# Attention with one fp32 product for probabilities times values, turned blocks evicted once by ScalarE or VectorE, and merge gates by Sigmoid

## The chip, the cores and the metric

The kernel runs on one core of a Trainium2 chip. The metric is device time in microseconds (us). The kernel before took 2310.82 us, the median of three runs (2308.23 to 2312.32). Engines: TensorE (PE in the profile, PEld its weight loads), VectorE (DVE), ScalarE (ACT), GpSimd (POOL), and SyncE (SP), which issues DMAs.

## What is computed

One hybrid decoder block on 1024 tokens of width 1024, all in float32. Two attention mixers run on the same normalised input. Their outputs are merged by sigmoid gates, projected, and followed by a mixture of experts. Cut to what this change touches:

```python
def masked_softmax(logits, mask):
    l = jnp.where(mask, logits, NEG); m = jnp.max(l, -1, keepdims=True)
    e = jnp.where(mask, jnp.exp(l - m), 0.0)
    return e / jnp.maximum(jnp.sum(e, -1, keepdims=True), 1e-30)
# NSA: 8 heads in 2 key-value groups; per 128-query tile three branches:
#   cmp (compressed keys), sel (selected blocks, causal), win (last 512 keys)
#   out = g0 * pc @ vc + g1 * ps @ vs + g2 * pw @ vw
# FoX: 8 heads, causal, with forget decay F added to the logits:  out = p @ v
g_merge_a, g_merge_b = jnp.split(jax.nn.sigmoid(mg), 2, axis=-1)
mixed = (g_merge_a * (y_a @ w_o_nsa) + g_merge_b * (y_b @ w_o_fox)) @ w_out
```

## The kernel before

The program is a row of blocks, each ended by a barrier of all engines: constants, input norm, gates, `fox`, `nsa`, `merge`, `project_out`, `route`, `experts`, `combine`. The change touches `fox`, `nsa` and `merge`.

**Attention.** `fox` handles its 8 heads as 4 pairs, `nsa` its 8 heads as 4 pairs in 2 groups. A pair is cut into units (`Unit`, L489): one head, one tile of 128 queries, one branch, `nk` keys. A fox pair has 16 units with `nk` from 128 to 1024. An nsa pair has 48: per head and tile one cmp unit (64 keys), one sel unit (128 to 1024) and one win unit (128 to 640). A unit's keys are cut into chunks of up to 512.

Each unit goes through these steps:

1. PE, `scores` (L548): q times keys into the PSUM tile S, as fp32r products with the high and low part of the keys (L554, L557; L556 adds the mask in fox).
2. DVE, `add_bias` (L636, instruction L646): adds the bias and takes the row minimum, from PSUM S to SBUF X. ACT, `exps` (L606, L611): exp with its row sum.
3. PE, `turn` (L560, L568): transposes X in 128-column blocks into the PSUM tile T, which has two slots of one chunk each.
4. ACT, `hi` (L614, L622): copies the chunk from T to `PTh`, rounded to fp32r. Then DVE, `lo` (L650, L657): reads T again, subtracts `PTh` and writes `PTl`. Only this subtraction frees the slot of T and makes the chunk ready for the product.
5. PE, `weigh` (L571): for each 128-key block two fp32r products (L579, L580). The stationary operand is the block of `PTh`, then of `PTl`; the moving one is `v`, 128 columns wide: 64 of the high part of the values beside 64 of the low part.
6. DVE, `combine` (L670, L680 or L683): scales the 128 columns and adds them into `y2`, which keeps both halves apart. POOL (`attend_pool`, L710) prepares the factors (L721, L727).

The order on each queue is written out. PE: `scores(n+2)`, `turn(n)`, `weigh(n-1)`. ACT: `exps(n+1)`, `hi(n)`. DVE: `add_bias(n+2)`, `lo(n)`, `invert(n)`, `combine(n-1)`. At the end of a pair `fold` (L704) adds the two halves of `y2`: one head on POOL in the middle of the pair (L735, ahead of the next `guard`), the other on DVE after the last `combine` (L697). Then PE turns y (L597) and DVE evicts two tiles of 512 columns into `yT` (L700). Before each pair, PE projects queries, keys and values; `values_act` and `values_dve` (L788, L792) write the high part of the values on ACT and then, from it, the low part on DVE. In fox PE waits for that before the first scores (L851), as they share the PSUM tile S.

**Merge.** 16 bodies (8 column blocks in two halves of the tokens, `over_columns`, L1149). In each, PE makes y times w_o (L1197, fp32) and the gate logits (L1204 to L1206, three fp32r products); it starts body n when body n-2 is used up. ACT splits the next weights (L1216, L1217) and takes exp of the negated logits (L1234, L1235). DVE runs a chain of 16 small steps for the adaLN row (L1266), the low part of the next weights (L1248), and then the gate: add 1 (L1274), reciprocal (L1275), and two products with PSUM (L1276, L1277). POOL adds the two (L1296). Between the halves both engines also split the other half of `hT` (L1222, L1254). The next block starts with the load of `w_out` (L1334).

Of the kernel before, what the change touches and what calls it, by code (L numbers as in the profile page):

```python
# [18 lines left out]
ALU = mybir.AluOpType  # L19
# [7 lines left out]
P = 128  # L27
S = 1024
# [453 lines left out]
CR_LO = 2  # L482
# [21 lines left out]

class AttentionBuffers:


    def __init__(self, nc, ctx, tag):
# [6 lines left out]
        self.PTh = [sb(f"{tag}_PTh{s}", [P, S], F32R) for s in range(2)]  # L515
        self.PTl = [sb(f"{tag}_PTl{s}", [P, S], F32R) for s in range(2)]
# [5 lines left out]
        self.y2 = sb(f"{tag}_y2", [P, NT, 2, P])  # L522
# [3 lines left out]
        self.hi_done, self.lo_done = sem(f"{tag}_hi_done"), sem(f"{tag}_lo_done")  # L526
        self.pv_done, self.sum_used = sem(f"{tag}_pv_done"), sem(f"{tag}_sum_used")
        self.inv_done, self.fac_ready = sem(f"{tag}_inv_done"), sem(f"{tag}_fac_ready")
        self.combined, self.folded = sem(f"{tag}_combined"), sem(f"{tag}_folded")
# [12 lines left out]
def attend_pe(pe, g, a, units, t, operands):  # L542
# [3 lines left out]
    u0, c0 = t * N, t * (C + Y_CHUNKS)  # L546
# [46 lines left out]
    pe.wait_ge(a.folded, t * 2 + 2)  # L593
    for half in range(2):
        pe.wait_ge(a.lo_done, c0 + C + half + 1)
# [5 lines left out]
def attend_act(act, a, units, t):  # L601
    N, C = len(units), n_chunks(units)
    before = [n_chunks(units[:n]) for n in range(N + 1)]
    u0, c0, h0 = t * N, t * (C + Y_CHUNKS), t * C
# [9 lines left out]
    def hi(n):  # L614
        u = units[n]
        act.wait_ge(a.pv_done, u0 + n + 1)
        for j, (lo, end) in enumerate(u.chunks):
            c = before[n] + j
            w = min(P, u.nk)
            cols = max(P, end - lo)  # L620
            act.wait_ge(a.turned, c0 + c + 1 + CR_TURN)
            act.activation(a.PTh[n % 2][0:w, lo:lo + cols], a.T[c % 2][0:w, 0:cols], ACT.Copy).then_inc(a.hi_done, 1)  # L622

    exps(0)
    for n in range(N):
        if n + 1 < N:
            exps(n + 1)
        hi(n)


def attend_dve(dve, a, units, t, bias_of, gated, yT):
    N, C = len(units), n_chunks(units)
    before = [n_chunks(units[:n]) for n in range(N + 1)]
    u0, c0, h0 = t * N, t * (C + Y_CHUNKS), t * C
# [15 lines left out]
    def lo(n):  # L650
        u = units[n]
        for j, (start, end) in enumerate(u.chunks):
            c = before[n] + j
            w = min(P, u.nk)
            cols = max(P, end - start)
            dve.wait_ge(a.hi_done, h0 + c + 1)
            dve.tensor_tensor(a.PTl[n % 2][0:w, start:start + cols], a.T[c % 2][0:w, 0:cols],  # L657
                              a.PTh[n % 2][0:w, start:start + cols].bitcast(F32), ALU.subtract
                              ).then_inc(a.lo_done, 1)

# [9 lines left out]
    def combine(n):  # L670
        u = units[n]
        y = a.y2[:, u.i, u.h, :]
# [15 lines left out]
    for n in range(N):  # L688
        if n + 2 < N:
            add_bias(n + 2)  # L690
        lo(n)
# [4 lines left out]
    dve.wait_ge(a.combined, u0 + N + CR_COMB)  # L696
    fold(dve, a, 1)  # L697
    for half in range(2):
        dve.wait_ge(a.turned, c0 + C + half + 1 + CR_TURN)
        dve.tensor_copy(yT[:, bass.ds(t, 1), half * 512:(half + 1) * 512], a.T[half][:, :].unsqueeze(1)  # L700
                        ).then_inc(a.lo_done, 1)


def fold(eng, a, h):  # L704

# [1561 lines left out]
```

## Time and profile before

| | |
|---|---|
| timed, median of 3 | 2310.82 us |
| the profiled execution | 2303.76 us, span 2301.8 us |
| busy PE / DVE / ACT / POOL | 1985.8 / 1464.0 / 1024.8 / 333.9 us |
| mean granted TensorE clock | 0.908 of 2.4 GHz |
| fox, four pairs | about 113 to 460 us of the span |
| nsa, four pairs | about 460 to 1040 us |
| merge | about 1040 to 1351 us |

A matmul's recorded duration holds its pipeline, so that back-to-back matmuls overlap: their cost is the distance of their starts. A float32 matmul stands in the records as two entries, an fp32r matmul as one.

### The profile page before, as it was taken

How to read it: one execution, taken by the hardware profiler on the slowest of the kernel's cores; microseconds unless marked ns; L12 is line 12 of the kernel's file. 1: busy time of each engine (PE TensorE's matmuls, PEld its weight loads, DVE VectorE, ACT ScalarE, POOL GpSimd, SP SyncE). 2: the span in 40 equal slices, each digit the busy share in tenths (PEclk: the TensorE clock that was granted, in tenths of full speed). 3: DMA queues.
4: the chain of work that ended last, by engine and by line, in shares of the span. 5: the costliest groups of instructions: out<-in, count | busy, mean ns of one | idle time of the engine just before them, and what ended most of it. 6: DMA issues, size and time to landing. Idle time of an engine off the chain costs nothing. (4 is left out here: it accounts for less than half of the span.)

```text
span 2301.8 us, 31928 instructions
## 1 busy us (share of the span) xinstructions
PE 1985.8 (86%) x9394; PEld 1486.8 (65%) x9394; DVE 1464.0 (64%) x2434; ACT 1024.8 (45%) x1511; POOL 333.9 (15%) x637
## 2 busy tenths in 40 slices
PE   1699999999999989899999979937999999999760
PEld 0366866866868658686666634426877777777550
DVE  5634634614747138587999963256888888888635
ACT  2223523414636036462121212205777777777534
POOL 0200000011212002120000001112222222222003
PEclk9799999997969969899999989968999999999885
DMA  8110110510000000105555551126999999999726
GB/s 268 35 40 19 46 27 18 182 28 10 1 10 1 2 10 2 28 0 137 137 138 137 146 203 55 55 92 240 397 398 398 398 399 399 399 398 382 292 82 228
DMA packets 236323, 358.92 MB, mean 156 GB/s; under 512 B 27201, under 2 KB 125513, under 8 KB 236113
## 3 DMA queue, kind: packets, MB, share of 16 engines
q1 hardware_dynamic: 222802, 308.18, 38.8%
q0 software_dynamic: 7200, 26.22, 3.1%
q10 hardware_dynamic: 6240, 23.60, 2.5%
q8 instruction: 32, 0.52, 0.1%
q14 instruction: 49, 0.40, 0.1%
HBM read 323.33 MB, written 34.64 MB: 156 GB/s over the span
## 5 line engine op out<-in xcount | busy, mean ns | idle before, releaser
L2044 DVE TENSOR_TENSOR w_lo<-room,w_hi 128x2048 fp32r<-128x2048 f32 x102 | 232.9, 2285 | 48.4 <-ACT w_hi L1942 48.4
L1942 ACT ACTIVATE w_hi<-room 128x2048 fp32r<-128x2048 f32 x102 | 194.9, 1913 | 25.4 <-DMA room<-in_w_exp_down_dram 20.8
L2044 DVE TENSOR_TENSOR w_lo<-wup,w_hi 128x2048 fp32r<-128x2048 f32 x68 | 155.5, 2291 | 55.2 <-ACT w_hi L1942 55.2
L1942 ACT ACTIVATE w_hi<-wup 128x2048 fp32r<-128x2048 f32 x68 | 129.9, 1916 | 98.1 <-DMA wup<-in_w_exp_up_dram 77.9
L579 PE MATMUL nsa_O<-nsa_v,nsa_PTh 128*128 128x128 f32 x528 | 142.6, 305 | 4.9 <-DVE nsa_PTl L657 4.3
L657 DVE TENSOR_TENSOR nsa_PTl<-nsa_T,nsa_PTh 128x512 fp32r<-128x512 f32 (+4 forms) x256 | 112.3, 459 | 51.7 <-ACT nsa_PTh L622 51.0
L622 ACT ACTIVATE nsa_PTh<-nsa_T 128x512 fp32r<-128x512 f32 (+4 forms) x256 | 98.8, 411 | 98.9 <-PE nsa_T L568 97.3
L1858 PE MATMUL GP<-w_hi,xT_hi 128*128 128x512 f32 x272 | 113.1, 416 | 33.3 <-DVE xT_lo L2037 33.3
L611 ACT ACTIVATE nsa_X<-nsa_X,nsa_low 128x64 f32<-128x64 f32 (+4 forms) x192 | 116.1, 605 | 52.7 <-DVE nsa_low L646 51.9
L580 PE MATMUL nsa_O<-nsa_v,nsa_PTl 128*128 128x128 f32 x528 | 137.4, 295 | 0.0
L1889 PE MATMUL YP<-w_hi,aT_hi 128*128 128x512 f32 x272 | 111.8, 411 | 17.7 <-DVE aT_lo L2055 17.7
L646 DVE CUSTOM_DVE_ANT_0 nsa_X<-nsa_S,room 128x64 f32<-128x64 f32 (+4 forms) x192 | 104.2, 543 | 29.7 <-PE nsa_S L557 13.0
L568 PE MATMUL nsa_T<-ident,nsa_X 128*128 128x128 f32 x592 | 117.6, 312 | 4.7 <-DVE nsa_PTl L657 4.1
L579 PEld LDWEIGHTS nsa_O<-nsa_v,nsa_PTh 128*128 128x128 f32 x528 | 113.0, 214 | 10.5 <-DVE nsa_PTl L657 8.5
L1362 PE MATMUL oM<-w_out_sb,mt 128*128 128x512 f32 x256 | 116.5, 615 | 2.2 <-DMA w_out_sb<-in_w_out_dram 1.5
L1828 POOL COPY idx<-ids 128x1 uint32 x34 | 50.1, 1473 | 446.3 <-PE TX L1848 413.0
L580 PEld LDWEIGHTS nsa_O<-nsa_v,nsa_PTl 128*128 128x128 f32 x528 | 112.3, 213 | 0.0
L1266 DVE SCALAR_TENSOR_TENSOR mod_ffn<-mg_wada,csilu,mod_ffn 128x128 f32 (+1 forms) x256 | 104.7, 409 | 10.0 <-DVE mod_ffn L1266 1.9
L1204 PE MATMUL mg_ps<-mg_h_hi,mg_w_hi 128*128 128x512 f32 x256 | 105.7, 413 | 4.6 <-DVE mg_h_lo L1254 4.6
L1859 PE MATMUL GP<-w_lo,xT_hi 128*128 128x512 f32 x272 | 109.3, 402 | 0.0
L1858 PE MATMUL UP<-w_hi,xT_hi 128*128 128x512 f32 x272 | 109.2, 401 | 0.0
L1860 PE MATMUL GP<-w_hi,xT_lo 128*128 128x512 f32 x272 | 109.0, 401 | 0.0
(361 smaller groups left out, 4907.2 us busy)
## 6 DMA issues: line engine op xcount, KB each, us to landing
wup<-in_w_exp_up_dram SPq DMA_DIRECT2D x34, 2048.0 KB, 10.6
room<-in_w_exp_down_dram SPq DMA_DIRECT2D x34, 2048.0 KB, 11.2
wgate<-in_w_exp_gate_dram SPq DMA_DIRECT2D x17, 2048.0 KB, 11.6
room<-in_w_exp_gate_dram SPq DMA_DIRECT2D x17, 2048.0 KB, 11.6
expert_rows<-mod_ffn ACTq DMA_DIRECT2D x34, 512.0 KB, 6.2
mg_wada<-in_w_ada_dram SPq DMA_DIRECT2D x32, 512.0 KB, 3.9
mix_wq<-in_w_in_dram SPq DMA_DIRECT2D x16, 512.0 KB, 4.2
expert_rows<-room SPq DMA_DIRECT2D x16, 512.0 KB, 6.9
```

Source lines behind the costliest of these rows:

```text
L568: last = pe.transpose(a.T[c % 2][:, b - lo:b - lo + P], a.X[n % 3][:, b:b + P], g.ident[:, :])
L579: pe.matmul(out, a.PTh[n % 2][0:w, b:b + P], v(b // P), start=(b == 0), stop=False)
L580: last = pe.matmul(out, a.PTl[n % 2][0:w, b:b + P], v(b // P), start=False, stop=(b + P >= u.nk))
L611: act.activation(x, x, ACT.Exp, bias=a.low[:, n % 4:n % 4 + 1], scale=-1.0, accum_out=a.rsum[:, n % 4:n % 4 + 1]).then_inc(a.probs, 1)
L657: dve.tensor_tensor(a.PTl[n % 2][0:w, start:start + cols], a.T[c % 2][0:w, 0:cols], a.PTh[n % 2][0:w, start:start + cols].bitcast(F32), AL ...
L1362: last = pe.matmul(M[s][:, cols], mt[s][:, k, :], w[:, k, cols], start=(k == 0), stop=(k == ND - 1))
L1858: pe.matmul(out, xT_hi[:, k, :], hi[:, cols], start=(k == 0), stop=False)
L1859: pe.matmul(out, xT_hi[:, k, :], lo[:, cols], start=False, stop=False)
L1860: last = pe.matmul(out, xT_lo[:, k, :], hi[:, cols], start=False, stop=(k == ND - 1))
L1889: pe.matmul(out, aT_hi[:, k, :], hi[:, cols], start=(k == 0), stop=False)
L1942: act.activation(w_hi[n][:, part], raw[:, part], ACT.Copy).then_inc(hi_done, 1)
L2044: dve.tensor_tensor(w_lo[n][:, part], raw[:, part], w_hi[n][:, part].bitcast(F32), ALU.subtract).then_inc(lo_done, 1)
```

## The change

- `weigh` makes one float32 product per 128-key block. The stationary operand is the turned block `PT` in float32; the moving one is `v`, now 64 columns in float32. `PTh` and `PTl` become `PT`; `v` and `vc` lose their low half.
- Each chunk of T is copied to `PT` once, by ACT or by DVE. `chunk_owners` fixes which one while the program is built, by a running sum of estimated loads. In an nsa pair ACT has 46 of the 64 chunks (20 of 512, 6 of 384, 6 of 256, 7 of 128, 7 of a cmp unit) and DVE 18 (2 of 512, 7 of 128, 9 of a cmp unit); in a fox pair ACT has 18 of 24 and DVE 6 (3 of 512, 2 of 384, 1 of 128). Each engine has its own counting semaphore, and PE waits on the owner's.
- `combine` works on 64 columns, directly into `y`; both `fold`s go. The last eviction of a pair is shared: ACT copies the first 512 columns, DVE the second.
- `values_act` and `values_dve` copy one half each, side by side. The low part of `vc` goes.
- In merge ACT takes Sigmoid of the logits; the add and the reciprocal on DVE go.

```diff
+def chunk_owners(units):
+    load = {A: 0.0, V: 0.0}
+    owners = []
+    for u in units:
+        load[A] += 0.83 * u.nk + 360
+        load[V] += 1.04 * u.nk + 600
+        for lo, hi in u.chunks:
+            cost = {A: 0.83 * (hi - lo) + 170, V: 1.04 * (hi - lo) + 160}
+            who = min((A, V), key=lambda e: load[e] + cost[e])
+            load[who] += cost[who]
+            owners.append(who)
+    return owners
...
+    def free_slot(c):
+        who = count.owner(c - 2)
+        pe.wait_ge(a.out[who], count.done(who, max(c - 1, 0)))
...
-            pe.wait_ge(a.lo_done, c0 + c + 1)
+            free_slot(c)
...
-        pe.wait_ge(a.lo_done, c0 + before[n + 1] + CR_LO)
+        for who in (A, V):
+            pe.wait_ge(a.out[who], count.done(who, before[n + 1]))
         pe.wait_ge(a.combined, u0 + n + CR_COMB - 1)
-        out = a.O[n % 2][:, 0:P]
+        out = a.O[n % 2][:, 0:HD]
         for b in range(0, u.nk, P):
             w = min(P, u.nk - b)
-            pe.matmul(out, a.PTh[n % 2][0:w, b:b + P], v(b // P), start=(b == 0), stop=False)
-            last = pe.matmul(out, a.PTl[n % 2][0:w, b:b + P], v(b // P), start=False, stop=(b + P >= u.nk))
+            last = pe.matmul(out, a.PT[n % 2][0:w, b:b + P], v(b // P), start=(b == 0), stop=(b + P >= u.nk))
...
-    pe.wait_ge(a.folded, t * 2 + 2)
+    pe.wait_ge(a.combined, u0 + N + CR_COMB)
...
+def evict(eng, who, copy, a, units, t, n):
+    ...
+    mine = [(j, chunk) for j, chunk in enumerate(u.chunks) if count.owner(first + j) == who]
+    if mine:
+        eng.wait_ge(a.pv_done, t * len(units) + n + 1)
+    for j, (lo, end) in mine:
+        c = first + j
+        w, cols = min(P, u.nk), max(P, end - lo)
+        eng.wait_ge(a.turned, c0 + c + 1 + CR_TURN)
+        copy(a.PT[n % 2][0:w, lo:lo + cols], a.T[c % 2][0:w, 0:cols]).then_inc(a.out[who], 1)
...
-        hi(n)
+        evict(act, A, copy, a, units, t, n)
+    act.wait_ge(a.turned, c0 + C + 1 + CR_TURN)
+    copy(yT[:, bass.ds(t, 1), 0:512], a.T[0][:, :].unsqueeze(1)).then_inc(a.out[A], 1)
...
-        lo(n)
+        evict(dve, V, dve.tensor_copy, a, units, t, n)
         invert(n)
...
-        if n == N // 2 + 3:
-            pool.wait_ge(a.combined, u0 + N // 2 + CR_COMB)
-            fold(pool, a, 0)
...
 def values_act(act, ps, v):
-    return act.activation(v[:, :, 0:HD], ps[:, :].rearrange("p (n e) -> p n e", e=HD), ACT.Copy)
+    return act.activation(v[:, 0:NT, :], ps[:, 0:V_HALF].rearrange("p (n e) -> p n e", e=HD), ACT.Copy)
 def values_dve(dve, ps, v):
-    return dve.tensor_tensor(v[:, :, HD:P], ps[:, :].rearrange("p (n e) -> p n e", e=HD),
-                             v[:, :, 0:HD].bitcast(F32), ALU.subtract)
+    return dve.tensor_copy(v[:, NT:2 * NT, :], ps[:, V_HALF:].rearrange("p (n e) -> p n e", e=HD))
...
-                dve.wait_ge(a.proj_a, t * 3 + 3)
+                dve.wait_ge(a.proj_done, t * 3 + 3)
                 values_dve(dve, a.S[0], v).then_inc(a.proj_d, 1)
...
-                dve.tensor_tensor(vc[:, HD:P], a.O[1][LOW, HD:P], vc[:, 0:HD].bitcast(F32), ALU.subtract
...
-              act.activation(e[s][:, 0, :], bank[s][0][:, :], ACT.Exp, scale=-1.0)
-              act.activation(e[s][:, 1, :], bank[s][1][:, :], ACT.Exp, scale=-1.0).then_inc(exped, 1)
+              act.activation(e[s][:, 0, :], bank[s][0][:, :], ACT.Sigmoid)
+              act.activation(e[s][:, 1, :], bank[s][1][:, :], ACT.Sigmoid).then_inc(gated, 1)
...
-                chain.link(dve.tensor_scalar_add(e[s][:, :, :], e[s][:, :, :], 1.0))
-                chain.link(dve.reciprocal(e[s][:, :, :], e[s][:, :, :]))
```

## Rows read from the trace of the kernel before

**Rows 1.** The page's first part: busy time and share of each engine.
```profile
PE   1985.8 (86%) x9394; PEld 1486.8 (65%) x9394; DVE 1464.0 (64%) x2434; ACT 1024.8 (45%) x1511; POOL 333.9 (15%) x637
```

**Rows 2.** Stretches: length, busy PE, PEld, DVE, ACT, POOL (instructions), granted clock, DMA.
```profile
160.00:197.00 37.00, 35.90 (x280) 33.62 (x280) 29.14 (x89) 25.44 (x57) 4.61 (x17) 1.00 0.26 72
538.00:632.00 94.00, 90.14 (x576) 79.77 (x576) 69.19 (x257) 59.36 (x163) 20.84 (x98) 0.84 0.03 7
...
503.90:511.00 7.10, 7.10 (x66) 7.10 (x64) 1.23 (x1) 1.02 (x1) 0.00 (x0) 1.00 0.54 109
...
544.00:548.00 4.00, 4.00 (x17) 3.42 (x15) 2.54 (x12) 1.82 (x8) 1.10 (x6) 0.50 0.00 0
...
596.00:600.00 4.00, 4.00 (x18) 3.39 (x17) 2.64 (x11) 2.17 (x8) 1.06 (x6) 0.58 0.00 0
...
1041.00:1337.00 296.00, 291.20 (x1024) 195.43 (x1024) 273.74 (x354) 54.55 (x79) 22.46 (x16) 0.98 0.53 137
```

**Rows 3.** Waits in nsa, 538 to 1040: us in total, times, longest.
```profile
PEld nsa_O L579 <- DVE nsa_PTl L657: 11.6, 25, 1.4
...
PEld nsa_T L568 <- DVE nsa_PTl L657: 8.5, 22, 0.9
```

**Rows 4.** Timeline in a fox pair (start, us, instruction), back-to-back products of `weigh`.
```profile
196.01 0.27 PE L579 MATMUL fox_O<-fox_v,fox_PTh 128*128 128x128 f32 x1
...
196.12 0.28 PE L580 MATMUL fox_O<-fox_v,fox_PTl 128*128 128x128 f32 x1
```

**Rows 5.** One line's float32 products with 63 moving columns: ns min/median/max, starts.
```profile
L989 PE MATMUL nsa_O<-room,cmp_w x64: 269/288/291, 503.9 to 510.9; 128*128 128x63 f32 x64
```

**Rows 6.** Groups, 1388 to 1396: float32 products with 36 moving columns.
```profile
L1376 PE MATMUL oL<-w_router,h2T 128*128 128x36 f32 x16 | 2.2, 296 | 0.8 <-ACT h2T L1415 0.8
```

**Rows 7.** Groups by shape in one nsa pair, 538 to 632: busy us, mean ns, idle before.
```profile
L657 DVE TENSOR_TENSOR nsa_PTl<-nsa_T,nsa_PTh 128x512 fp32r<-128x512 f32 x22 | 15.0, 689 | 9.6 <-ACT nsa_PTh L622 9.6
...
L657 DVE TENSOR_TENSOR nsa_PTl<-nsa_T,nsa_PTh 128x128 fp32r<-128x128 f32 x14 | 4.0, 283 | 0.1
...
L622 ACT ACTIVATE nsa_PTh<-nsa_T 128x512 fp32r<-128x512 f32 (+4 forms) x64 | 24.7, 412 | 24.6 <-PE nsa_T L568 24.1
```

**Rows 8.** Timeline in the middle of an nsa pair.
```profile
591.85 1.28 POOL L706 TENSOR_TENSOR nsa_y<-nsa_y 128x512 f32<-128x512 f32 x1
...
593.45 0.16 DVE L666 RECIPROCAL nsa_inv<-nsa_rmax 128x1 f32<-128x1 f32 x1 [0.96 <-POOL nsa_rmax L721]
...
594.79 0.33 PE L579 MATMUL nsa_O<-nsa_v,nsa_PTh 128*128 128x128 f32 x1 [1.09 <-DVE nsa_PTl L657]
```

**Rows 9.** Timeline at the start of a fox pair's units.
```profile
159.06 1.22 DVE L793 TENSOR_TENSOR fox_v<-fox_S,fox_v 128x1024 fp32r<-128x1024 f32 x1 [6.28 <-ACT fox_v L789]
...
160.42 0.32 PE L554 MATMUL fox_S<-fox_kh,fox_q 128*128 128x128 f32 x1 [2.45 <-DVE fox_v L793]
```

**Rows 10.** Timeline at a pair's end: fox, then ACT after an nsa pair.
```profile
197.27 0.69 DVE L706 TENSOR_TENSOR fox_y<-fox_y 128x512 f32<-128x512 f32 x1
198.09 1.96 PE L597 MATMUL fox_T<-ident,fox_y 128*128 128x128 f32 x8 [1.24 <-DVE fox_y L706]
...
647.52 1.02 ACT L761 ACTIVATE nsa_q<-nsa_S 64x1024 fp32r<-64x1024 f32 x1 [13.97 <-PE nsa_S L742]
```

**Rows 11.** Timeline of merge: its middle, then its end.
```profile
1198.27 0.80 PE L1204 MATMUL mg_ps<-mg_h_hi,mg_w_hi 128*128 128x512 f32 x1 [4.63 <-DVE mg_h_lo L1254]
...
1337.43 0.59 ACT L1235 ACTIVATE mg_e<-mg_ps 128x512 f32<-128x512 f32 x1
...
1341.94 6.55 DVE L1275 RECIPROCAL mg_e<-mg_e 128x1024 f32<-128x1024 f32 x1
...
1350.01 1.26 POOL L1296 TENSOR_TENSOR room<-mg_e 128x512 f32 x1 [14.41 <-DVE mg_e L1277]
1351.57 0.37 SPq L1334 DMA_DIRECT2D w_out_sb<-in_w_out_dram  x1
```

**Rows 12.** Table loads of ACT, grouped over the whole span.
```profile
L761 ACT ACT_TABLE_LOAD x4 | 5.1, 1283 | 4.6 <-PEq L328 4.6
```

More of the change, by code:

```diff
@@ L481 @@
 CR_TURN = 6
-CR_LO = 2
+CR_OUT = 2
 CR_PV = 2
@@ L502, in n_chunks, with __init__, owner, done @@
     return sum(len(u.chunks) for u in units)
+A, V = "act", "dve"
+Y_OWNERS = (A, V)
+def chunk_owners(units):
[10 more added lines that the diff above has]
+    return owners
+class ChunkCount:
+    def __init__(self, units, t):
+        self.owners = [*chunk_owners(units), *Y_OWNERS]
+        self.base = {e: t * self.owners.count(e) for e in (A, V)}
+    def owner(self, c):
+        return self.owners[c]
+    def done(self, who, chunks):
+        return self.base[who] + (self.owners[:chunks].count(who) + CR_OUT)
 class AttentionBuffers:
@@ L514, in __init__ @@
         self.X = [sb(f"{tag}_X{s}", [P, S]) for s in range(3)]
-        self.PTh = [sb(f"{tag}_PTh{s}", [P, S], F32R) for s in range(2)]
-        self.PTl = [sb(f"{tag}_PTl{s}", [P, S], F32R) for s in range(2)]
+        self.PT = [sb(f"{tag}_PT{s}", [P, S]) for s in range(2)]
         self.low = sb(f"{tag}_low", [P, 4])
@@ L545, in attend_pe @@
     before = [n_chunks(units[:n]) for n in range(N + 1)]
-    u0, c0 = t * N, t * (C + Y_CHUNKS)
+    count = ChunkCount(units, t)
+    u0 = t * N
+    def free_slot(c):
+        who = count.owner(c - 2)
+        pe.wait_ge(a.out[who], count.done(who, max(c - 1, 0)))
     def scores(n):
@@ L591, in attend_pe @@
     weigh(N - 1)
-    pe.wait_ge(a.folded, t * 2 + 2)
+    pe.wait_ge(a.combined, u0 + N + CR_COMB)
     for half in range(2):
-        pe.wait_ge(a.lo_done, c0 + C + half + 1)
+        free_slot(C + half)
         for i in range(4):
@@ L598, in attend_pe, with attend_act, copy @@
         last.then_inc(a.turned, 1)
-def attend_act(act, a, units, t):
+def evict(eng, who, copy, a, units, t, n):
+    u = units[n]
+    count = ChunkCount(units, t)
+    first, c0 = n_chunks(units[:n]), t * (n_chunks(units) + Y_CHUNKS)
+    mine = [(j, chunk) for j, chunk in enumerate(u.chunks) if count.owner(first + j) == who]
[6 more added lines that the diff above has]
+        copy(a.PT[n % 2][0:w, lo:lo + cols], a.T[c % 2][0:w, 0:cols]).then_inc(a.out[who], 1)
+def attend_act(act, a, units, t, yT):
     N, C = len(units), n_chunks(units)
-    before = [n_chunks(units[:n]) for n in range(N + 1)]
-    u0, c0, h0 = t * N, t * (C + Y_CHUNKS), t * C
+    u0, c0 = t * N, t * (C + Y_CHUNKS)
+    def copy(out, in_):
+        return act.activation(out, in_, ACT.Copy)
     def exps(n):
@@ L612, in exps @@
                        accum_out=a.rsum[:, n % 4:n % 4 + 1]).then_inc(a.probs, 1)
[L614 to L622, printed above, removed]
     exps(0)
@@ L648, in add_bias @@
                                  accum_out=a.low[:, n % 4:n % 4 + 1]).then_inc(a.score_read, 1)
[L650 to L659, printed above, removed]
     def invert(n):
@@ L695, in attend_dve @@
     combine(N - 1)
[L696 to L704, printed above, removed]
-    eng.tensor_tensor(a.y[:, :, h * HD:(h + 1) * HD], a.y2[:, :, h, 0:HD], a.y2[:, :, h, HD:P], ALU.add
-                      ).then_inc(a.folded, 1)
+    dve.wait_ge(a.turned, c0 + C + 2 + CR_TURN)
+    dve.tensor_copy(yT[:, bass.ds(t, 1), 512:S], a.T[1][:, :].unsqueeze(1)).then_inc(a.out[V], 1)
 def attend_pool(pool, a, units, t, gate_of):
@@ L863, in _ @@
                 values_act(act, a.S[0], v).then_inc(a.proj_a, 1)
-                attend_act(act, a, units, t)
+                attend_act(act, a, units, t, yT)
         @block.gpsimd
@@ L880, in _ @@
             dve.sem_inc(a.score_read, CR_SCORE)
-            dve.sem_inc(a.lo_done, CR_LO)
+            for who in (A, V):
+                dve.sem_inc(a.out[who], CR_OUT)
             dve.sem_inc(a.combined, CR_COMB)
@@ L1033, in _ @@
                     queries_act(act, a.S[1], q).then_inc(a.proj_a, 1)
-                    attend_act(act, a, units, t)
+                    attend_act(act, a, units, t, yT)
         @block.gpsimd
@@ L1069, in _ @@
             dve.sem_inc(a.score_read, CR_SCORE)
-            dve.sem_inc(a.lo_done, CR_LO)
+            for who in (A, V):
+                dve.sem_inc(a.out[who], CR_OUT)
             dve.sem_inc(a.combined, CR_COMB)
@@ L1271, in body @@
                     split_h(1)
[L1272 to L1275 removed]
+                dve.wait_ge(gated, n + 1)
                 dve.tensor_tensor(e[s][:, 0, :], e[s][:, 0, :], bank[s][2][:, :], ALU.mult)
```

34 lines of the change are left out of this document (17 added, 17 removed).

## The prediction

> **What bounds the kernel now.** I read the page first: PE is busy for 86% of the span, DVE for 64% [rows 1]. A share over the whole span says little, so the busy times by stretch come next. In a fox pair's units PE is busy for 35.90 of 37 us at the full clock of 2.4 GHz. In the first nsa pair's units it is busy for 90.14 of 94 us, but the mean clock is 0.84: about a third of that stretch runs at 1.2 GHz, as the row from 544 to 548 shows, with 17 PE instructions in 4 us and no idle time. DVE is busy for 69.19 us in the same 94, ACT for 59.36 [rows 2]. So attention is bound by PE, with DVE close behind it. The waits then show what PE waits for in nsa: its weight loads stood 11.6 us ahead of the product and 8.5 us ahead of the transposes, both times for the subtraction that writes `PTl` [rows 3]. In merge PE is busy for 291.20 of 296 us while DVE is at 273.74, so DVE almost fills the time and is late wherever PE stops.
>
> The profiled execution took 2303.76 us, with a span of 2301.8 us. The sum below is made against it and then taken off the timed median of 2310.82 us, which is 7 us longer; I carry the difference over whole.
>
> **The product on PE.** Removed: two fp32r products per 128-key block, 528 blocks in nsa, 288 in fox, and 64 in the cmp units. They start 0.11 us apart, so a block costs 0.22 us [rows 4]. Added: one float32 product of 64 columns, which makes two entries. The nearest rows are the float32 products with 63 moving columns: 64 entries, their starts spread over 510.9 - 503.9 = 7.0 us, so 0.111 us for one and 0.222 us for a block [rows 5]. With 36 columns an entry is no cheaper: (2.2 - 0.28) / 15 = 0.128 us, in a stretch that was partly at a lower clock [rows 6]. So the moving columns don't set the price at this size, and this part comes out at 0. The ends are the 0.128 us (0.03 us more on each of 816 blocks, 26 us) and the cheaper product of the rivals.
>
> The Trainium skill, "FP8 and Floating Point Precision", section "TensorE Precision Notes", says that true fp32 takes four passes through the array. By that rule alone 64 columns would need 256 cycles, 0.107 us at 2.4 GHz, half of what the row shows. The same skill's "TensorE: Matmul & The Clock Gate", section "LDWEIGHTS (loading the stationary operand)", has the load go by the columns of the stationary operand; with that rule the trace agrees, since 36 and 63 moving columns cost alike.
>
> **The evictions.** In an nsa pair DVE now subtracts on 64 chunks, 0.689 us for one of 512 columns, 15.0 us for the 22 of that size; ACT copies the same 64 in 24.7 us [rows 7]. Afterwards DVE has 18 chunks. At 0.69 us for 2 of 512 and 0.283 us for 16 small ones [rows 7] that is 5.9 us, against some 29 us before. `combine` on 64 columns in place of 128 is shorter by some 0.07 us; the slope is that of the subtractions, (689 - 283) / 384 = 1.06 ns for a column. DVE falls from 69 to about 43 us of a pair. ACT goes from 24.7 to about 21 us of copies, as it keeps 46 chunks. Neither is then the limit; PE is. A turned chunk is ready one DVE instruction earlier (0.28 to 0.69 us), and its slot of T is free earlier too.
>
> What that gives to PE is bounded below by the one stall that surely goes: in the middle of a pair POOL's `fold` takes 1.28 us, the next row sum waits behind it, DVE waits 0.96 us for that, and PE 1.09 us for DVE [rows 8]. Four times, 4.4 us. It is bounded above by all idle time of the weight loads, 94 - 79.77 = 14 us a pair, 57 us. I take four fifths of the waits named for the subtraction, 0.8 x 20.1 = **16 us** for nsa, fold stall included, since these rows name the operation that goes. In fox PE is idle for 1.1 us of each 37 [rows 2]; I take half of 4.4, **2 us**. PE's `weigh` gets one more wait instruction. Queued behind it are the products and the next scores; both counts it waits for are reached earlier than the old one, so I put it at 0, with up to 0.05 us for each of 256 units (13 us) as the other end.
>
> **The clock.** After the stall in mid-pair the clock fell to 0.58 for 4 us [rows 2], 1.7 us of work lost. Some such falls go with the stalls: **3 us**, ends 0 and 15 us (the 94 us pair loses about 15 us to 1.2 GHz, four pairs 60, of which I allow a quarter). The long stretch at 1.2 GHz at a pair's start follows a gap for the queries that the change leaves alone, so I leave it too.
>
> **The values.** In fox PE stands still for 2.45 us between projection and first scores, while ACT copies for about 1.0 us and DVE then subtracts for 1.22 us [rows 9]. Afterwards both copy half, side by side: 0.69 us for the longer (512 columns), and 0.2 us of signals. 2.45 - 0.9 = 1.55 us, four times, **6.2 us**. In nsa the 7 us of compression products [rows 5] run in that time already: 0.
>
> **The pair's end.** DVE's `fold` runs 0.69 us from 197.27, and PE starts to turn y at 198.09 [rows 10]. Without it PE starts some 0.8 us earlier, 0.85 us with the shorter `combine`; eight pairs, **6.8 us**. ACT's new copy stands ahead of its 6 us of bias tables, which now begin after the last transposes instead of beside the last units. Behind them waits the copy of the next queries, which stood idle for 13.97 us [rows 10]; the delay of about 6 us stays inside that. Without that cover it would cost 6 us in each of three pairs.
>
> **Merge.** In the last body ACT is done with the exponentials at 1338.02. DVE, behind its chain of small steps, starts the reciprocal of 6.55 us only at 1341.94; POOL adds at 1350.01, and the load of `w_out` is issued at 1351.57 [rows 11]. DVE runs without a gap here, so with 7.2 us (the reciprocal and the add) gone from the body before, its small steps end near 1334 and it waits for ACT. Then: 1338.02, two products 1.3 us, 0.1 us, POOL 1.26 us, and 0.3 us to the load, which makes 1341.1. **10.4 us**, all of it on the path, because the next block's first large product waits for that load. In the middle of merge PE waits 4.63 us for the split of `hT` [rows 11]. DVE came to it 2.2 us after ACT's weights were ready, held up by the reciprocals; then it is on time: **2.2 us**. In the other bodies PE didn't wait, so the 7.2 us a body are free time of DVE and worth nothing. A Sigmoid needs its own table: the trace has loads of 1.283 us, once in each of fox's four rounds [rows 12]. One for each round of merge's loops would lie in ACT's idle time; in the last body it could cost 1.3 us. I count 0.
>
> "ScalarE: Activation LUTs" of the Trainium skill, section "Table sets: the hidden batching unit", prices a switch of sets at about 2.66 us with its drain. By that the last body would give 2.7 us less.
>
> **Sum.** 16 + 2 + 3 + 6.2 + 6.8 + 10.4 + 2.2 = 46.6 us. 2303.76 - 46.6 = 2257.2 for a profiled execution, and 2310.8 - 46.6 = **2264 us** timed.
>
> **Rivals.**
>
> *Only the edges gain.* The waits on the subtraction turn into waits for ACT, which keeps 46 of 64 chunks and does each behind the next unit's exp. For it: ACT's copies already waited 24.1 us for the transposes, a sign of latency, not load. Against it: the chain is shorter by a whole instruction. Then only 6.2 + 6.8 + 10.4 + 2.2 = 25.6 us are left: 2285 us. Chance 0.2.
>
> *The product is cheaper.* If moving columns did set the price, 64 float32 columns would cost half of the 0.22 us: 816 x 0.11 = 90 us less, 2174 us, or some 2200 us if ACT then holds PE up. The four-pass rule above gives this. The rows with 63 and 36 columns speak against it. Chance 0.05.
>
> *The clock stays down, and the kernel is slower.* PE spends a third of an nsa pair at 1.2 GHz although it isn't idle there [rows 2]. If the new product brought such a stretch of 25 us into the second head of the four nsa pairs and into both heads of the four fox pairs, 12 stretches, that would be 300 us at half speed, 150 us lost: about 2410 us. The case turns the result from 93 us more at 1.2 GHz on, since half of that is the 46.6 us. Against it: the 7.1 us of products with 63 columns kept the full clock [rows 2]. Chance 0.07.
>
> *More than expected.* The clock recovers earlier in the nsa pairs, or more of the 57 us of idle weight loads goes: 2235 us or less. Chance 0.08.
>
> *It does next to nothing,* because a dearer product (26 us) or the added waits (13 us) eat the rest. Chance 0.03.
>
> **Numbers.** The forecast itself has 0.57, with its own range from 2240 to 2280 us. The range from 2230 to 2292 us adds the first rival and leaves out about 0.18. A change of 0.2%, 4.6 us, is what a measurement of this kernel can tell from none. Faster: 0.57 + 0.2 + 0.05 + 0.08 = 0.90. Same: 0.03. Slower: 0.07.
>
> **What the next profile would show.** The groups of the new product: starts 0.111 us apart for each entry at full clock; 0.055 us would be the cheaper product. DVE near 43 us and ACT near 57 us in an nsa pair. Weight loads that wait for evictions for less than 5 us over nsa. The gap ahead of fox's first scores near 0.9 us, PE turning y 0.1 us after the last `combine`. In merge, some 7 us of idle DVE in each body, and the load of `w_out` issued some 4 us after PE's last product. Idle weight loads that name ACT's copies would mean the first rival; more slices at 0.5 in nsa without idle PE, the slow one.

## The result and the profile after

The kernel after takes 2214.68 us (median of four runs, 2206.98 to 2233.36), the kernel before 2309.53 beside it: ratio 0.9606, 95% interval 0.9537 to 0.9676. A second set of six runs gave 2227.23 us against 2308.64, ratio 0.9622 (0.9584 to 0.9659). So the change takes off 87 to 91 us. I had forecast 46.6. The direction was right; the time lies below the range.

The page's first part says where work went. PE's instructions are as many as before [rows 1], its busy time is 62 us lower, and DVE's is 246 us lower:

```profile
PE   1923.6 (87%) x9394; PEld 1451.3 (66%) x9394; DVE 1217.7 (55%) x2128; ACT 1003.6 (46%) x1429; POOL 322.8 (15%) x629
```

The stretches that answer [rows 2]: one fox pair's units, one nsa pair's, and merge. Then the whole of fox from the first scores to the last pair's end (length, busy PE, PEld, DVE, ACT, POOL with instructions, granted clock, DMA). After:

```profile
158.00:193.00 35.00, 34.82 (x280) 33.11 (x279) 20.17 (x70) 21.42 (x50) 3.32 (x16) 1.00 0.28 76
511.00:593.00 82.00, 81.83 (x570) 74.02 (x569) 47.94 (x209) 50.26 (x142) 18.96 (x96) 0.90 0.03 8
965.00:1254.00 289.00, 284.64 (x1024) 192.47 (x1024) 168.92 (x334) 62.37 (x84) 22.17 (x16) 1.00 0.54 141
...
158.00:435.00 277.00, 271.33 (x1728) 217.68 (x1727) 108.63 (x305) 112.10 (x228) 13.17 (x64) 0.99 0.22 67
```

Before, the same views of stretches that I had not read for the forecast: the whole of fox, and two short ones in it.

```profile
160.00:460.00 300.00, 284.27 (x1728) 225.28 (x1728) 151.28 (x386) 122.58 (x248) 18.33 (x68) 0.95 0.20 61
...
248.50:251.90 3.40, 3.40 (x16) 3.01 (x14) 2.26 (x10) 2.15 (x7) 0.62 (x3) 0.50 1.20 311
...
286.10:289.50 3.40, 3.40 (x8) 1.85 (x7) 1.38 (x2) 0.00 (x0) 0.00 (x0) 0.51 0.00 0
```

The number to read is the clock. Before, fox has a mean of 0.95: it falls to 1.2 GHz behind a gap, at 248.5 behind the wait for the values and at 286.1 behind the one for the fold. I call such a stretch at 1.2 GHz a fall. After, the mean is 0.99; one fall of 3.4 us is left, in the third pair, behind a wait of 0.96 us. The first nsa pair's units run at 0.90 where they ran at 0.84 [rows 2]; this second figure says less, as all four pairs ran at 0.79 to 0.91 before, at 0.90 in this profile and at 0.82 to 0.90 in a second profile of the same kernel. PE is busy in nearly all of each stretch in both kernels, so a busy share alone does not show this.

The waits of PE over nsa, after (us in total, times, longest), answer [rows 3]:

```profile
PEld nsa_O L619 <- ACT nsa_PT L661: 0.9, 4, 0.2
...
PEld nsa_T L607 <- ACT nsa_PT L661: 0.6, 4, 0.2
```

20.1 us of waits for the subtraction have become 1.5 us of waits for the copy. The operations by shape in an nsa pair, which answer [rows 7], then the product in the timeline of a fox pair, for [rows 4, 5]:

```profile
L661 ACT ACTIVATE nsa_PT<-nsa_T 128x512 f32<-128x512 f32 x20 | 11.6, 592 | 5.7 <-PE nsa_T L607 5.7
...
L653 DVE COPY nsa_PT<-nsa_T 128x512 f32<-128x512 f32 x2 | 1.4, 688 | 0.4 <-PE nsa_T L607 0.4
```

```profile
189.75 3.18 PE L619 MATMUL fox_O<-fox_v,fox_PT 128*128 128x64 f32 x27
```

27 entries take 3.18 us; less the 0.28 us of the last, that is 0.1115 us an entry, two entries a block: 0.223 us.

The edges, after: the first scores of a fox pair (for [rows 9]), the turning of y (for [rows 10]), the middle of merge and its end (for [rows 11]).

```profile
157.72 0.32 PE L593 MATMUL fox_S<-fox_kh,fox_q 128*128 128x128 f32 x1 [0.96 <-DVE fox_v L821]
...
193.31 1.09 PE L636 MATMUL fox_T<-ident,fox_y 128*128 128x128 f32 x8 [0.38 <-DVE fox_y L718]
...
1118.82 0.50 PE L1234 MATMUL mg_ps<-mg_h_hi,mg_w_hi 128*128 128x512 f32 x1 [2.75 <-DVE mg_h_lo L1284]
...
1257.03 1.26 POOL L1323 TENSOR_TENSOR room<-mg_e 128x512 f32 x1 [13.31 <-DVE mg_e L1304]
...
1258.59 0.37 SPq L1361 DMA_DIRECT2D w_out_sb<-in_w_out_dram  x1
```

The waits that I named as signs came out close to the forecast: 0.96 us for 0.9 in fox, and the load of `w_out` is issued 4.3 us after PE's last product, which ended at 1254.3. In merge's middle 1.9 us of the 2.2 went. The busy times named for an nsa pair missed: DVE 48 us for 43, ACT 50 for 57. So each gap shrank as worked out, and yet the gain was twice the sum. The experiments look for the rest.

### The profile page after: what moved, and what is told of

The parts are those of the page before. It is cut to its first block and busy times, and to the rows that moved or that the text cites. A ratio compares the mean times of both kernels' runs of the same rounds, so it can differ in the third digit from the quotient of the medians.

```text
span 2205.2 us, 31188 instructions
## 1 busy us (share of the span) xinstructions
PE 1923.6 (87%) x9394; PEld 1451.3 (66%) x9394; DVE 1217.7 (55%) x2128; ACT 1003.6 (46%) x1429; POOL 322.8 (15%) x629
## 5 line engine op out<-in xcount | busy, mean ns | idle before, releaser
L619 PE MATMUL nsa_O<-nsa_v,nsa_PT 128*128 128x64 f32 x1056 | 139.6, 279 | 0.0
L619 PEld LDWEIGHTS nsa_O<-nsa_v,nsa_PT 128*128 128x128 f32 x1056 | 137.2, 203 | 2.0 <-issue 0.8
L607 PE MATMUL nsa_T<-ident,nsa_X 128*128 128x128 f32 x592 | 109.1, 296 | 0.7
L1917 PE MATMUL YP<-w_lo,aT_hi 128*128 128x512 f32 x272 | 108.6, 399 | 0.0
L1918 PE MATMUL YP<-w_hi,aT_lo 128*128 128x512 f32 x272 | 108.3, 398 | 0.0
L661 ACT ACTIVATE nsa_PT<-nsa_T 128x512 f32<-128x512 f32 (+4 forms) x184 | 80.4, 452 | 59.7 <-PE nsa_T L607 58.8
L1887 PE MATMUL UP<-w_hi,xT_lo 128*128 128x512 f32 x272 | 106.7, 392 | 0.0
```

What stands on the lines that cost most here:

```text
L619: last = pe.matmul(out, a.PT[n % 2][0:w, b:b + P], v(b // P), start=(b == 0), stop=(b + P >= u.nk))
L1887: last = pe.matmul(out, xT_lo[:, k, :], hi[:, cols], start=False, stop=(k == ND - 1))
L1917: pe.matmul(out, aT_hi[:, k, :], lo[:, cols], start=False, stop=False)
L1918: last = pe.matmul(out, aT_lo[:, k, :], hi[:, cols], start=False, stop=(k == KD - 1))
```

## The experiments

All were timed in five rounds beside the kernel before, in three sets with medians of 2310.95, 2308.64 and 2308.32 us for it, so runs of different sets are best compared by their ratios. In one table, the difference being (1 - ratio) x 2310 us:

| kernel | median us | ratio (95%) | below before |
|---|---|---|---|
| product alone | 2308.82 | 0.9990 (0.9975 to 1.0006) | 2 |
| product, values | 2300.68 | 0.9957 (0.9939 to 0.9975) | 10 |
| product, no folds | 2274.22 | 0.9863 (0.9836 to 0.9891) | 32 |
| product, values, no folds | 2266.21 | 0.9805 (0.9776 to 0.9834) | 45 |
| all of attention | 2244.57 | 0.9706 (0.9680 to 0.9732) | 68 |
| merge alone | 2294.94 | 0.9944 (0.9925 to 0.9964) | 13 |
| after, second set | 2227.23 | 0.9622 (0.9584 to 0.9659) | 87 |
| after, two fp32r products | 2222.45 | 0.9617 (0.9591 to 0.9643) | 88 |
| after, edges back | 2250.45 | 0.9744 (0.9720 to 0.9768) | 59 |
| after, gap half filled | 2227.62 | 0.9652 (0.9626 to 0.9679) | 80 |
| after, gap filled | 2197.42 | 0.9513 (0.9489 to 0.9537) | 113 |
| after, more gaps filled | 2196.06 | 0.9512 (0.9482 to 0.9541) | 113 |

**The product, from both sides.** First the kernel before with the new product alone:

```diff
-        out = a.O[n % 2][:, 0:P]
+        out = a.O[n % 2][:, 0:HD]
-            pe.matmul(out, a.PTh[n % 2][0:w, b:b + P], v(b // P), start=(b == 0), stop=False)
-            last = pe.matmul(out, a.PTl[n % 2][0:w, b:b + P], v(b // P), start=False, stop=(b + P >= u.nk))
+            last = pe.matmul(out, a.PTh[n % 2][0:w, b:b + P], v(b // P), start=(b == 0), stop=(b + P >= u.nk))
```

> The kernel before with one float32 product of 64 columns per block; both evictions of every chunk, both folds, the values one after the other and the old merge gates stay (the low parts it computes are zero and are not used). Theory 1, the chain: the long falls of the clock in nsa and the short ones in fox follow stalls of TensorE, and these go with the second eviction; then this edit alone gives little, 2295 to 2310 us, with some 40 us at 1.2 GHz in fox and 150 to 170 in nsa as before. Theory 2, the product itself: two fp32r products of 128 columns bring the clock down where one float32 product of 64 does not; then this edit brings most of the gain nobody priced, 2250 to 2265 us, with under 100 us at 1.2 GHz in nsa. Theory 3, the edges (fold, serial values): as theory 1 here, 2295 to 2310 us.

Then the kernel after with the old pair of products:

```diff
-            last = pe.matmul(out, a.PT[n % 2][0:w, b:b + P], v(b // P), start=(b == 0), stop=(b + P >= u.nk))
+            pe.matmul(out, a.PT[n % 2][0:w, b:b + P], v(b // P), start=(b == 0), stop=False)
+            last = pe.matmul(out, a.PT[n % 2][0:w, b:b + P], v(b // P), start=False, stop=(b + P >= u.nk))
```

> The kernel after, with PT and v in fp32r and two products of 128 moving columns per block, both with the same block of PT (the low part of the probabilities is left out and the row sums are doubled, so that only its accuracy changes). Single evictions, edges and merge stay as after. Theories 1 and 3: as after within 5 us, 2210 to 2225 us, as two such products cost the 0.22 us of one float32 product. Theory 2: the clock falls as before, 40 to 60 us slower, 2255 to 2275 us.

The one is 2 us below before, with an interval that holds 1.0. The other is at 0.9617 where after is at 0.9622. Theory 2 falls: the product neither costs nor gives time that these intervals could show, and it doesn't move the clock. The fox stretch of the product-alone kernel still has the 0.95 of before:

```profile
160.00:458.00 298.00, 283.24 (x1728) 226.08 (x1728) 150.80 (x385) 123.13 (x248) 18.84 (x68) 0.95 0.20 62
```

**The edges.** On top of the product: no folds and the values side by side. Without the folds `combine` writes 64 columns in place of 128 as well (DVE is busy for 66 us of an nsa pair, not 70), so what is called folds below is both.

```diff
-        y = a.y2[:, u.i, u.h, :]
+        y = a.y[:, u.i, u.h * HD:(u.h + 1) * HD]
...
-    fold(dve, a, 1)
...
-            fold(pool, a, 0)
...
+    return dve.tensor_copy(v[:, NT:2 * NT, 0:HD], ps[:, 512:].rearrange("p (n e) -> p n e", e=HD))
```

> The kernel with the product alone changed, and without the two folds and with the values copied side by side; still two evictions of every chunk, the last tiles of y both on VectorE, the old merge gates. Theory 1: the edges give their own 13 us (6.2 for the values, 6.8 for the pair's end) and some 5 us for the fold in mid-pair, 2280 to 2295 us. Theory 2: 2235 to 2250 us, as it adds 15 us to the product's gain. Theory 3: the falls of the clock go here: fox falls from 44 to under 20 us at 1.2 GHz and nsa from 168 to under 100, 2235 to 2260 us.

It gave 45 us, 43 more than the product alone. That is above the 15 to 30 of theory 1 and short of the 50 to 75 of theory 3, which had both stages lose their falls; only fox did. Fox, and one nsa pair's units:

```profile
158.00:438.00 280.00, 272.63 (x1726) 217.03 (x1725) 141.83 (x381) 120.61 (x248) 13.29 (x64) 1.00 0.22 66
...
628.00:721.00 93.00, 91.14 (x572) 80.89 (x573) 65.96 (x256) 55.11 (x160) 19.14 (x96) 0.83 0.02 6
```

Fox has no fall left, and its stretch is 18 us shorter than with the product alone (280 against 298). In nsa a fall of 34 us stands at the start of each pair; gone are the stall in mid-pair and what followed it. The falls can be counted in the two profiles, over fox and nsa: those behind the waits for the queries last 113 us with the product alone and 136 without the edges; all others 92 and 20 us. At 0.4 us lost for each (worked out below) the 72 us less are worth some 29 us; the longer falls at the pairs' starts took some 9 back in this execution. Two more runs split the 43 us, each with one of the two edits.

> The kernel with the product alone changed, and without the two folds (combine writes 64 columns straight into y); the values still one after the other, two evictions of every chunk, the old merge gates. With the values side by side as well, the set before gave 43 us. If the folds cost only their own gaps: 6.8 us for the pair's end and 5 for the mid-pair, 12 us below before, 2295 to 2299 us. If the clock falls behind them: in the product-alone run it fell behind every fold at a fox pair's end (3.4 to 6.8 us) and in three of four mid-pairs of nsa (3.4 to 20.5 us), together some 50 us with the pair ends of nsa; at 0.4 us lost for each (an nsa pair of 90.1 us with 32 us at 1.2 GHz takes 83.2 us with 17) that is 20 us more, 32 us below before, 2275 to 2282 us.

> The kernel with the product alone changed, and with the values copied side by side; the folds stay. Own gap only: 6.2 us, 2302 to 2305 us. With the falls of 3.4 us behind each of fox's four gaps: 4 x 3.4 x 0.4 = 5.5 us more, 12 us below before, 2295 to 2299 us. If the two kinds of gap only matter together, this run is under 6 us below before and the one without folds under 20.

Without the folds it is 32 us below before, which is the forecast with the clock in it (32), not the one without (12). The values give 10 us (12 forecast), with an interval from 6 to 14, which does not tell the forecast with the clock in it (12) from the one without (6.2). 30 and 8 us over the product alone make 38, near the 43 of both. What a fold does in the middle of an nsa pair is seen in the run that keeps the folds, as a wait and the stretches around it:

```profile
579.54 0.66 PE L579 MATMUL nsa_O<-nsa_v,nsa_PTh 128*128 128x64 f32 x4 [1.08 <-DVE nsa_PTl L656]
```

```profile
570.00:579.00 9.00, 8.31 (x61) 6.98 (x60) 6.54 (x32) 4.94 (x20) 3.86 (x14) 1.00 0.01 3
580.50:601.00 20.50, 20.50 (x84) 18.02 (x82) 11.35 (x40) 8.75 (x26) 3.24 (x16) 0.50 0.01 2
601.00:610.00 9.00, 9.00 (x72) 8.37 (x72) 7.59 (x26) 6.01 (x16) 1.68 (x9) 1.00 0.00 1
```

A stall of 1.08 us stands ahead of 20.5 us at 1.2 GHz, in which PE is never idle. I had priced the stall. In this profile the same stall was followed by 20.5 us in the third pair too and by 6.8 us in the other two; with the product alone by 3.4, 6.8, none and 20.5 us; in the kernel before by 3.4 and 6.8 us and twice by none.

Last, the edges put back into the kernel after:

```diff
+    fold(dve, a, 1)
...
+            fold(pool, a, 0)
...
+    eng.tensor_tensor(a.spare[h][:, :, :], y, y, ALU.add).then_inc(a.folded, 1)
...
+    return dve.tensor_tensor(v[:, :, :], ps, v[:, :, :], ALU.min)
```

> The kernel after, with before's edges put back as extra work: VectorE adds one head of y onto itself into a spare tile behind the last combine and TensorE waits for it, GpSimd does so for the other head in mid-pair ahead of its next row sum, and the values pass through both engines one after the other (the results are unchanged). Single evictions, the product and merge stay as after. If the edges cost only their own gaps (6.2 + 6.8 + 4.4 us): 17 us slower than after, 2225 to 2240 us. If the clock falls behind such gaps: the seven falls of 3.4 to 6.8 us in fox come back (in the profile at 1.2 GHz some 30 us in fox's units and pair ends) and some in nsa, 35 to 50 us slower than after, 2245 to 2270 us.

28 us slower than after (0.9744 against 0.9622), between the 17 and the 35 to 50 of the two forecasts; the median itself, 2250.45 us, lies in the range given for the second. The profiles confirm the clock's part, but less of it: from fox's first scores to merge's first product this kernel took 846 us and after, in the profile of the same set, 827 us. Of these 19 us some 10 are the clock (24 us more at 1.2 GHz, at 0.4 us each), which leaves 9 for the gaps, not 17. The rest of the 28 us lies outside attention and stays unassigned. Of the falls in fox those behind the values came back in three pairs, with 3.4 to 6.8 us each; behind the fold the first three pair ends kept the full clock, though TensorE waited there for 1.10 us. The first pair's end, then the wait and the fall at the second pair's start:

```profile
197.22 1.09 PE L638 MATMUL fox_T<-ident,fox_y 128*128 128x128 f32 x8 [1.10 <-DVE fox_spare L744]
...
242.52 0.47 PE L595 MATMUL fox_S<-fox_kh,fox_q 128*128 128x128 f32 x1 [2.45 <-DVE fox_v L834]
```

```profile
242.40:249.20 6.80, 6.68 (x27) 6.10 (x27) 2.75 (x12) 3.21 (x10) 0.82 (x4) 0.50 0.92 230
```

**The single evictions.** All of attention, with the old merge gates:

```diff
-              act.activation(e[s][:, 0, :], bank[s][0][:, :], ACT.Sigmoid)
-              act.activation(e[s][:, 1, :], bank[s][1][:, :], ACT.Sigmoid).then_inc(gated, 1)
+              act.activation(e[s][:, 0, :], bank[s][0][:, :], ACT.Exp, scale=-1.0)
+              act.activation(e[s][:, 1, :], bank[s][1][:, :], ACT.Exp, scale=-1.0).then_inc(exped, 1)
...
+                chain.link(dve.tensor_scalar_add(e[s][:, :, :], e[s][:, :, :], 1.0))
+                chain.link(dve.reciprocal(e[s][:, :, :], e[s][:, :, :]))
```

> The whole change in attention, with the old merge gates (exp, add, reciprocal). All theories: 2230 to 2240 us, if merge gives what I forecast (12.6 us) or a little more. Theory 1: this run is 45 to 60 us below the one with product and edges; theories 2 and 3: under 25 us below it.

At 2244.57 us it is above the 2230 to 2240 that I gave for it. It is 23 us below the kernel with product and edges (68 against 45): under 25, as for theories 2 and 3, not the 45 to 60 of theory 1. An nsa pair with a fall of nearly the same length at its start (31 us within the pair against 32) shows the evictions' own share:

```profile
625.00:715.00 90.00, 89.12 (x572) 80.55 (x572) 48.81 (x211) 50.18 (x142) 18.96 (x96) 0.83 0.02 6
```

90 us against the 93 of the pair from 628 above, at the same clock of 0.83: 3 us a pair, 12 in nsa. In that pair of 93 us PE's weight loads waited 3.6 us for the subtraction, in this one 0.4 us for the copy. The longest of PE's own waits in the pair of 93 us stood near its end:

```profile
716.76 0.92 PE L567 MATMUL nsa_T<-ident,nsa_X 128*128 128x128 f32 x5 [0.75 <-DVE nsa_PTl L655]
```

A fox pair's units went from 36.8 to 35.6 us, 5 in all. That is 17 of the 23 us (the fox figures are the times from first scores to the turning of y, in pairs without a fall). The other two nsa pairs of this run took 83 us at 0.90, as their falls lasted 17 us. The run without folds has such short falls in two pairs as well, with the old evictions, so I do not put them down to the evictions; the rest of the 23 us stays unassigned.

**Merge alone.**

> The kernel before with the change in merge alone (Sigmoid on ScalarE; no add, no reciprocal). My forecast had 12.6 us for it. In the profiles so far the stretch from merge's first product to the first product with w_out is 323.3 us before, 321.9 with the old gates behind the new attention, and 306.4 after: if that is merge's own, 15 to 17 us, 2292 to 2297 us. If the 30 us between the attention-only run and the kernel after all came from merge, 2278 to 2283 us.

13 us, as forecast (12.6). From the attention-only run to the first result of after it was 30 us, 17 more than that; most of the 17 was not merge's, as the second set of after, at 2227, is only 17 us from that run in all (19 by the ratios).

**After, once more.**

> The kernel after itself, beside the others of this set. 2205 to 2225 us. The profiles so far have nsa pairs with 17 us at 1.2 GHz at their start and others, in the same code, with 31 to 34 us; if that differs from execution to execution, this run's profile may show either.

At 2227.23 us it lies just above the range. Its six times run from 2208 to 2233 us, and its profile shows both kinds of pair start. The first scores of the first pair with the wait for the queries ahead of them; then two stretches of that pair, and two of the last: the stop of TensorE for the queries, then the fall.

```profile
516.08 0.41 PE L593 MATMUL nsa_S<-cmp_kh,nsa_q 128*128 128x64 f32 x1 [4.71 <-DVE nsa_q L793]
```

```profile
511.00:514.00 3.00, 0.37 (x1) 0.00 (x0) 0.51 (x1) 2.04 (x2) 0.00 (x0) 1.00 0.00 0
514.00:548.00 34.00, 31.92 (x128) 28.16 (x128) 15.72 (x67) 13.88 (x45) 5.75 (x29) 0.50 0.06 16
895.60:899.70 4.10, 0.00 (x0) 0.00 (x0) 1.99 (x2) 2.04 (x2) 0.00 (x0) 1.00 0.00 0
899.70:917.00 17.30, 16.71 (x66) 14.44 (x67) 7.74 (x40) 8.53 (x31) 3.77 (x19) 0.51 0.36 91
```

The code and the gap (4.7 us) are the same; the fall lasts 34 or 17 us. The first profile of after (2206.98 us) had 17 us in all four pairs, this one in two, and a pair costs 90 or 83 us by it. This spread of up to 28 us can account for medians of after that differ by 13 us; the mean clock of an execution goes with its time (0.938 at 2206.98 us, 0.922 at 2233.36 us).

**The gap ahead of a pair, filled.** The forecast had left the long fall at a pair's start alone. Five float32 products that nobody reads go into the wait for the queries:

```diff
                     project_columns(pe, a, 1, w.q, hT)
+                    for _ in range(5):
+                        pe.matmul(a.O[0][:, :], g.ident[:, :], hT[:, 0, 0:512], start=True, stop=True)
```

> The kernel after, with five float32 products of 512 moving columns (4.4 us) behind each nsa pair's projection of the queries; nothing reads them. TensorE stands still there for 4.7 us and then runs at 1.2 GHz for 17 us, in each of four pairs. If idle time of TensorE brings the clock down: no fall behind the projection, 8.5 us less in each pair, 25 to 34 us faster than after, 2180 to 2195 us. If the clock is taken down for the work TensorE does (a limit on its power, the small units, a change of the kind of product): the fall comes anyway and this run is 0 to 10 us slower than after, 2210 to 2230 us.

2197.42 us; by the ratios (0.9513 against 0.9606 and 0.9622) 21 to 25 us faster than after, at or below the low end of the 25 to 34 forecast. The products in the gap, the pair's first scores, and the pair's units:

```profile
606.60 4.45 PE L1033 MATMUL nsa_O<-hT,ident 128*128 128x512 f32 x10
611.47 0.29 PE L593 MATMUL nsa_S<-cmp_kh,nsa_q 128*128 128x64 f32 x1 [0.42 <-DVE nsa_q L793]
```

```profile
611.00:688.00 77.00, 75.65 (x573) 68.68 (x572) 48.16 (x211) 49.80 (x142) 18.95 (x96) 1.00 0.03 7
```

In the profiled execution (2192.21 us) all four pairs run at 1.00 and take 76.7 us. So the fall followed the idle time, not the work: more work in its place took it away. Against the 83.2 us with a fall of 17, a microsecond at 1.2 GHz cost 6.5 / 17 = 0.38 us; against 90.1 with 32 it cost 0.42. In fox a pair of after took 35.6 us without a fall and 37.2 with one of 3.4 us, 0.46 each.

Two of the five products, so that 3.0 us stay idle:

> The kernel after, with two of the five extra products behind each nsa pair's projection of the queries: TensorE then stands still for some 2.9 us in place of 4.7. If any gap of that size still brings the clock down for as long: 2207 to 2230 us, as after. If the time at 1.2 GHz goes down with the gap: 2195 to 2212 us. With all five it was 2197 and no fall.

```profile
516.11 0.29 PE L593 MATMUL nsa_S<-cmp_kh,nsa_q 128*128 128x64 f32 x1 [2.99 <-DVE nsa_q L798]
```

```profile
517.40:548.00 30.60, 30.43 (x123) 26.93 (x123) 13.51 (x62) 13.61 (x45) 5.80 (x29) 0.50 0.06 17
```

2227.62 us, as the second set of after; by the ratios (0.9652 against 0.9622) 7 us slower, with intervals that overlap. A gap of 3.0 us brings falls of 17 to 31 us as one of 4.7 us brings 17 to 34. Taking a third of the gap away bought nothing that shows.

More of attention's gaps filled (one product behind fox's values, three and two around the compression, five behind the queries as before; a gap of 3.3 us between the two groups stays, and a fall of 6.8 us with it):

> The kernel after, with the five extra products behind each projection of the queries, one behind fox's projection of the values (a gap of 1.0 us), and three and two around the small products of the compression (gaps of 2.6 and 1.6 us, twice each). The falls of 3.4 us in fox and of 6.8 to 10.2 us at the two group starts should go too: 27 us of fall at 0.4 are 11 us less than with the five alone; fox's product may delay its first scores by 0.1 us. 2183 to 2192 us. If the falls there come from something else than idle time: 2195 to 2199 us.

2196.06 us, no better than the five alone; I had forecast 2183 to 2192. Fox did go to 1.00 throughout; it had done so with its gaps of 1 us unfilled in two other profiles (product and edges; after with two fp32r products), so this alone does not show what filling them did. And in its profile the first nsa pair fell for 27 us:

```profile
489.00:508.00 19.00, 18.79 (x44) 7.93 (x42) 2.44 (x3) 7.45 (x5) 0.00 (x0) 1.00 0.00 0
508.00:511.50 3.50, 2.93 (x18) 2.44 (x19) 1.85 (x13) 2.13 (x11) 1.00 (x5) 0.99 0.54 150
511.50:538.80 27.30, 27.30 (x112) 24.13 (x111) 12.10 (x54) 11.56 (x35) 4.74 (x24) 0.50 0.01 1
```

No single wait there was longer than 0.42 us. The small first units, with PE busy for 2.93 of 3.5 us, were enough this once; the other three pairs did the same and kept 1.00. So idle time ahead brings the clock down, but it is not the only thing that can, and what decides is open. It can be more frequent than one profile shows: the fastest of this kernel's six executions took 2185 us at a mean clock of 0.952, the profiled one 2194 us at 0.944, the others had 0.941 to 0.945.

## Why the prediction was wrong, by its steps

- **Product, 0 us: right.** 0.223 us a block, and 2 us less alone, with an interval that holds 0. The rival of a cheaper product fell with it, and so did the slow one.
- **Evictions, 16 + 2 us: the mechanism right, the size somewhat low.** Without the fold stall (4.4), which the experiments count with the folds, I had 13.6 us; the runs show 23, of which 17 are traced to shorter units. The 3 us by which every nsa pair got shorter include a tail I left out: near a pair's end, where nothing else is left to run, PE waited 0.75 us for the subtraction, and that counts in full. DVE has 48 us in a pair, not 43, and ACT 50, not 57 (my own terms, 59.4 - 24.7 + 21, give 56): recorded durations overlap, and some 4 us of ACT's bias tables stood inside the old stretch (the first began at 627.57), which I did not see.
- **Clock, 3 us: the step that failed.** It was read from nsa alone, where one fall of 4 us behind the mid-pair stall was priced, and set at 3 of at most 15 us. Fox stood for me as "35.90 of 37 us at the full clock", because that stretch ended before the pair's end. Seven falls of 3.4 us and more stood behind its gaps, at every pair's end and every start but the first. Values and folds together gave 43 us where I had 6.2 + 6.8 + 4.4 = 17.4, and 3 for the clock. The 26 us between them match the some 29 us by which falls got fewer in those two profiles; by the medians' intervals (8 us either way) the match is rough, and 3 us of it are the fold in the middle of a fox pair. From the kernel before to after, falls other than those behind the queries went from 82 us to 20 and 31 in the two profiles, some 20 to 25 us at 0.4 each, where the forecast had 3. The 26 us are the largest part of the 41 to 44 that the forecast missed; the extra of the evictions (9) is next, and 6 to 10 us are what the whole change gives beyond the sum of its parts (2 + 43 + 23 + 13 = 81), within the intervals' width.
- **The pair's start, left alone: right that it stays, wrong as a fixed cost.** The fall there lasts 17, 27 or 34 us from one pair to the next before, 17 or 34 after, so a single profile can make the change look better or worse by some 7 us a pair.
- **Values, 6.2 us: right for the gap** (2.45 to 0.96 us); 8 us over the product alone. The clock's part in that is within the noise, and the shorter gap was itself followed by a fall of 3.4 us in one or two of fox's pairs.
- **Pair end, 6.8 us: right for the gap** (1.24 to 0.38 us), short by the falls. The fold in the middle of a fox pair I did not price at all; with it a pair's units took 37.6 us, without it (and with the narrower `combine`) 36.8, 0.8 us in each of four.
- **Merge, 12.6 us: right.** 13 alone. At the end the gap ahead of the next block went from 15.34 to 4.94 us (10.4 forecast, 10.4 seen), in the middle from 4.63 to 2.75 (1.9 for 2.2). The tables cost nothing on the path, as counted: merge has six loads of 1.283 us, none in its last body.
- **Rivals.** "More than expected" is the one that came, at a chance of 0.08. (The four cases outside the range have chances of 0.23 together; that the range leaves out only 0.18 takes some of them as falling inside it, and the text does not say which.) Its reason, a clock that recovers earlier and fewer idle weight loads, was the right kind; I had all the rows to see it in, had I asked for the clock of the stretches behind each gap that the change closes.

The Trainium skill, "TensorE: Matmul & The Clock Gate", section "Terms", takes half of the throttled time as the loss when the clock is halved. The runs here show less, 0.38 to 0.46 of it. The same page's section "A second HAM failure mode: psum-queue depth-cycling" tells of a kernel in which frequent short pauses of TensorE between groups of products made its clock swing; the single stall of 1.08 us ahead of 20.5 us at 1.2 GHz resembles it. The 2.66 us for a switch of tables that the prediction takes from "ScalarE: Activation LUTs" of the Trainium skill stand in that page's section "What ACT_TABLE_LOAD costs", drain included. The trace of after shows less: in merge a load starts at 988.30 us, right behind the instruction before it, and the next instruction starts at 989.60.

## What to carry to other kernels

A gap of TensorE costs its own length and then what the clock loses behind it; for the edges closed here the second was the larger when they were taken out (some 26 us against 17) and about the same when they were put back (10 against 9). For every gap that a change opens or closes, read the granted clock of the stretch behind it before you write down its price. A wait that can't be removed can be filled: products into an unused bank took 21 to 25 us off the kernel after when they filled nearly the whole gap (0.42 us left of 4.7), and nothing when they left 3.0 us. One profile in which a fall is missing or short proves little, as the falls differ between executions of the same code.

## What the hardware showed that I had not expected

- The same gap of 4.7 us was followed by 34 us at 1.2 GHz in one pair and 17 in another of the same execution.
- Idle time of 1.1 us in mid-pair, the fold's stall, was followed by 3.4 to 20.5 us at 1.2 GHz in nine of twelve pairs (before, product alone, product with values) and by none in three; 0.96 us ahead of a fox pair was followed by a fall in one pair of four in one profile of after and in two in the other; at a fox pair's end 1.25 us was followed by a fall in each of four pairs before, 1.10 us in one of four with the edges put back into the kernel after.
- A fall of 27 us came in a pair without any wait over 0.42 us, once in the eight filled pairs that were profiled.
- Two fp32r products of 128 moving columns and one float32 product of 64 cost the same over some 880 blocks: 2 us apart on the one side and 1 us on the other, known to 4 us on the one and to some 10 us on the other.
